# Gated-delta mixer: order and row width of the first loads, bank of the key-query products, engine of a level eviction, and place of the out-projection

### What does this kernel compute?

```python
def chunk_gated_delta(q, k, v, g, beta, s0):   # CHUNK = 64, float32
    ...
    gcum = jnp.cumsum(g, axis=-1)
    incl = jnp.tril(jnp.ones((CHUNK, CHUNK), dtype=bool))
    strict = jnp.tril(jnp.ones((CHUNK, CHUNK), dtype=bool), -1)
    diff = gcum[..., :, None] - gcum[..., None, :]
    decay = jnp.where(incl, jnp.exp(jnp.where(incl, diff, 0.0)), 0.0)
    k_beta = k * beta[..., None]
    v_beta = v * beta[..., None]
    a_low = jnp.where(strict, jnp.einsum('bhnid,bhnjd->bhnij', k_beta, k) * decay, 0.0)
    lmat = a_low + jnp.eye(CHUNK, dtype=f32)
    rhs = jnp.concatenate([v_beta, k_beta * jnp.exp(gcum)[..., None]], axis=-1)
    sol = lax.linalg.triangular_solve(lmat, rhs, left_side=True, lower=True, unit_diagonal=True)
    u_vals, w_keys = sol[..., :DV], sol[..., DV:]
    att = jnp.einsum('bhnid,bhnjd->bhnij', q, k) * decay
    q_dec = q * jnp.exp(gcum)[..., None]
    k_tail = k * jnp.exp(gcum[..., -1:] - gcum)[..., None]
    g_tail = jnp.exp(gcum[..., -1])
    xs = tuple(jnp.moveaxis(t, 2, 0) for t in (u_vals, w_keys, q_dec, att, k_tail, g_tail))

    def step(S, inp):
        u_n, w_n, qd_n, att_n, kt_n, gt_n = inp
        v_new = u_n - jnp.einsum('bhck,bhkv->bhcv', w_n, S)
        o_n = jnp.einsum('bhck,bhkv->bhcv', qd_n, S) + jnp.einsum('bhij,bhjv->bhiv', att_n, v_new)
        S = S * gt_n[..., None, None] + jnp.einsum('bhck,bhcv->bhkv', kt_n, v_new)
        return S, o_n

    s_fin, o = lax.scan(step, s0.astype(f32), xs)
    o = jnp.moveaxis(o, 0, 2).reshape(B, H, T, DV)
    return o, s_fin
def gdn_out(o, z, o_gain, w_out):
    B, H, T, DV = o.shape
    o = o.transpose(0, 2, 1, 3)
    zf = z.reshape(B, T, H, DV).astype(jnp.float32)
    o = o * lax.rsqrt(jnp.mean(o * o, axis=-1, keepdims=True) + RMS_EPS) * o_gain.astype(jnp.float32) * jax.nn.silu(zf)
    return o.reshape(B, T, H * DV).astype(z.dtype) @ w_out

def first_block(...):                          # D_MODEL 1024, SEQ 256, CTX_LEN 256, 8 heads of 128
    ...
        mod = c_act @ w_mod[i] + b_mod[i]
        sh_m, sc_m, gt_m, sh_f, sc_f, gt_f = [t[:, None, :] for t in jnp.split(mod, N_MOD, axis=-1)]
        u = modulate(rmsnorm(h, norm_mix_g[i]), sh_m, sc_m)
    ...
            uc = modulate(rmsnorm(hc, norm_mix_g[i]), mod_c[0], mod_c[1])
        if kind == MIXER_GDN:
            y, yc = gated_deltanet(u, uc, gdn_w_in[j], gdn_conv_w[j], gdn_a_log[j], gdn_dt_bias[j],
                                   gdn_o_gain[j], gdn_w_out[j], ctx_carry)
    ...
        h = h + gt_m * y
        h = h + gt_f * ec_moe(modulate(rmsnorm(h, norm_ffn_g[i]), sh_f, sc_f),
                              moe_w_router[i], moe_w_gate[i], moe_w_up[i], moe_w_down[i])
    ...
    return rmsnorm(h, final_g)
```

### Which lines change?

- The four early slabs of `w_mod` are cut by rows of the weight (two row blocks, 2048 columns) and no longer by columns (eight row blocks, 512 columns), and summed over the slabs in the bank. Masks, gate weights and gate constants are loaded behind the first head's key weights. The weights of head 4 are loaded ahead of the writing of the first inverses.
- The first key projection waits for `uT` chunk by chunk; chunks 6 and 7 are transposed into banks 1 and 2.
- The key-query products and the modulation rows go to bank 7, not to bank 4, and no longer wait for `bv`; VectorE makes `v_rows` before the next key convolution, and reads the products in a step of its own (`products_kept`), in the levels behind the 32-wide evictions.
- The first 32-wide eviction (`G32`) goes from VectorE to ScalarE, `Y` is loaded before `X`, and the wait for `X` stands behind the first product.
- Of the out-projection, heads 0 to 3 are made ahead of the output transposes of pair 2, and heads 4 and 5 behind them.
- The first expert slab is loaded only once the last 64-wide product is made.

```diff
--- before.py
+++ after.py
@@ -246,6 +246,11 @@
                     done = {0: "qz_ps", 1: "k_ps", 2: "v_ps", 3: "qz_ps"}[j]
                     sp.wait_ge(hd.sem[done], hd.at(h - 1, done))
                 sp.dma_start(wh[:, :, j, :], w_in[:, :, j * D + h * P:j * D + (h + 1) * P]).then_inc(s_w[j], 16)
+                if h == 0 and j == 1:
+                    sp.dma_start(wab[:], w_in[:, :, 4096:4128]).then_inc(s_ab, 16)
+                    sp.dma_start(alog[:], a["gdn_a_log"].rearrange("o d h -> o (d h)").to_broadcast((P, 16))).then_inc(s_ab, 16)
+                    sp.dma_start(dtb[:], a["gdn_dt_bias"].rearrange("o d h -> o (d h)").to_broadcast((P, 16))).then_inc(s_ab, 16)
+                    sp.dma_start(masks[:], a["const"][:, N_SHARED:, :]).then_inc(s_ab, 16)
 
         def mod_slab(h):
             if h > 0:
@@ -276,22 +281,22 @@
             sp.wait_ge(s_inw, 32 * (p + 1))
             if p > 0:
                 sp.wait_ge(pr.sem["vn_ps"], pr.at(p - 1, "vn_ps"))
-            blocks_loaded(sp, p, 0)
+            blocks_loaded(sp, p, 1)
             if p not in (0, PAIRS - 1):
-                blocks_loaded(sp, p, 1)
+                blocks_loaded(sp, p, 0)
 
         for n in range(EARLY_MOD):
-            env.load(sp, n, w_mod[:, :, n * 512:(n + 1) * 512])
-            if n == 1:
-                sp.dma_start(masks[:], a["const"][:, N_SHARED:, :]).then_inc(s_ab, 16)
-                sp.dma_start(wab[:], w_in[:, :, 4096:4128]).then_inc(s_ab, 16)
-                sp.dma_start(alog[:], a["gdn_a_log"].rearrange("o d h -> o (d h)").to_broadcast((P, 16))).then_inc(s_ab, 16)
-                sp.dma_start(dtb[:], a["gdn_dt_bias"].rearrange("o d h -> o (d h)").to_broadcast((P, 16))).then_inc(s_ab, 16)
+            env.load(sp, n, w_mod[:, 2 * n:2 * n + 2, 0:2048])
         head_weights(0)
         mod_slab(0)
         for h in range(1, HEADS):
-            head_weights(h)
-            mod_slab(h)
+            if h != 4:
+                head_weights(h)
+            if h == 3:
+                mod_slab(h)
+                head_weights(h + 1)
+            else:
+                mod_slab(h)
             if h == 2:
                 sp.dma_start(env.wr[:], a["moe_w_router"][0].rearrange("(k p) n -> p k n", p=P)).then_inc(s_wr, 16)
             if h % 2 == 0:
@@ -304,6 +309,9 @@
         sp.wait_ge(hd.sem["mod_ps"], HEADS)
         sp.dma_start(ring[:, 4, :].rearrange("p (k n) -> p k n", k=KC), w_out[:, :, 512:1024]).then_inc(s_wo[1], 16)
         blocks_out(PAIRS - 1)
+        sp.wait_ge(s_xl, 128 * PAIRS)
+        sp.wait_ge(s_yl, 128 * PAIRS)
+        sp.wait_ge(pr.sem["Y64_ps"], pr.at(PAIRS - 1, "Y64_ps"))
         env.moe_prefetch(sp, 3, 4)
 
         sp.wait_ge(pr.sem["oT"], pr.at(PAIRS - 1, "oT"))
@@ -346,13 +354,18 @@
 
         def xn_transposed(k):
             for t in range(4):
-                i = nc.tensor.transpose(ps[(0, 1, 2, 3, 5, 6, 0, 1)[k]][:, t * P:(t + 1) * P], xrow[:, t, k * P:(k + 1) * P], ident)
+                i = nc.tensor.transpose(ps[(0, 1, 2, 3, 5, 6, 1, 2)[k]][:, t * P:(t + 1) * P], xrow[:, t, k * P:(k + 1) * P], ident)
             i.then_inc(pre.next("xnT_ps"), 1)
 
         pe.wait_ge(pre.sem["c_act"], 1)
         for n in range(EARLY_MOD):
             pe.wait_ge(env.full[n], 16)
-            groups(ps[4], n, n).then_inc(env.slab_free, 1)
+            w = ring[:, n, :].rearrange("p (k n q c) -> p k q n c", k=2, n=4, q=4)
+            for kk in range(2):
+                for q in range(4):
+                    i = nc.tensor.matmul(ps[4][32 * q:32 * q + 32, :], cact[:, 2 * n + kk, :], w[:, kk, q], start=(n == 0 and kk == 0), stop=(n == EARLY_MOD - 1 and kk == 1),
+                                         skip_group_check=True)
+            i.then_inc(env.slab_free, 1)
             if n < 2:
                 for k in range(3 * n, 3 * n + 3):
                     if k < 4:
@@ -363,12 +376,14 @@
             i = nc.tensor.transpose(ps[7][:, n * P:(n + 1) * P], ktok[:, 0, 0, n, :], ident)
         i.then_inc(pre.next("modT_ps"), 1)
         for k in (6, 7):
-            pe.wait_ge(pre.sem["uT_d" if k == 6 else "uT_a"], 1)
+            pe.wait_ge(pre.sem["uT_a" if k == 6 else "uT_d"], k - 5)
             xn_transposed(k)
 
-        def project(out, j, tok0, start=True):
+        def project(out, j, tok0, start=True, waited=False):
 
             for k in range(KC):
+                if waited:
+                    pe.wait_ge(pre.sem["uT_a" if k % 2 else "uT_d"], k // 2 + 1)
                 i = nc.tensor.matmul(out, wh[:, k, j, :], uT[:, k, tok0:2 * T], start=(start and k == 0), stop=(k == KC - 1),
                                      skip_group_check=True)
             return i
@@ -380,7 +395,7 @@
                 got("kconv", h - 1)
             if scanned(h) is not None:
                 gotp("G64", scanned(h))
-            project(ps[0][:, :], 1, 0).then_inc(hd.next("k_ps"), 1)
+            project(ps[0][:, :], 1, 0, waited=(h == 0)).then_inc(hd.next("k_ps"), 1)
 
         def qz_projected(h):
 
@@ -420,7 +435,8 @@
 
             got("sq", h)
             if h:
-                got("length", h - 1)
+                got("att", h - 1)
+                got("modT", h - 1)
             if scanned(h) is not None:
                 gotp("oqb", scanned(h))
             for n in range(6):
@@ -436,8 +452,7 @@
 
             got("vsilu", h)
             if h:
-                got("att", h - 1)
-                got("modT", h - 1)
+                got("bv", h - 1)
             for t in range(4):
                 i = nc.tensor.transpose(ps[4][:, t * P:(t + 1) * P], vT[:, t * P:(t + 1) * P], ident)
             i.then_inc(hd.next("Tv_ps"), 1)
@@ -458,12 +473,12 @@
                 i = nc.tensor.matmul(ps[3][:, t * P:(t + 1) * P], kt[:, t * P:(t + 1) * P], kt[:, t * P:(t + 1) * P],
                                      start=(t == 0), stop=True, skip_group_check=True)
             i.then_inc(hd.next("kk_ps"), 1)
-            got("bv", h)
             got("mod_row", h)
+            got("length", h)
             for t in range(2):
-                nc.tensor.matmul(ps[4][:, t * P:(t + 1) * P], kt[:, T + t * P:T + (t + 1) * P], qt[:, t * P:(t + 1) * P],
+                nc.tensor.matmul(ps[7][:, T + t * P:T + (t + 1) * P], kt[:, T + t * P:T + (t + 1) * P], qt[:, t * P:(t + 1) * P],
                                  start=(t == 0), stop=True, skip_group_check=True)
-            nc.tensor.transpose(ps[4][:, T:T + P], mrow[:], ident).then_inc(hd.next("kq_ps"), 1)
+            nc.tensor.transpose(ps[7][:, 0:P], mrow[:], ident).then_inc(hd.next("kq_ps"), 1)
 
         def tail(h):
             v_tokens(h)
@@ -491,7 +506,6 @@
             hb, par = last_head(p), p % 2
             if p < PAIRS - 1:
                 tail(hb)
-            pe.wait_ge(s_xl, 128 * (p + 1))
             pe.wait_ge(s_yl, 128 * (p + 1))
             got("kconv", hb)
             for hh in range(2):
@@ -503,6 +517,7 @@
                                              start=True, stop=True, skip_group_check=True)
             i.then_inc(pr.next("G32_ps"), 1)
             gotp("G32", p)
+            pe.wait_ge(s_xl, 128 * (p + 1))
             if p == PAIRS - 1:
                 gotp("oT", p - 1)
             got("zsilu", hb)
@@ -543,6 +558,7 @@
             hb, par = last_head(p), p % 2
             gotp("Y64_a", p)
             gotp("Y64_d", p)
+            got("bv", hb)
             got("att", hb)
             got("modT", hb)
             got("argT", hb)
@@ -595,10 +611,8 @@
                 i = nc.tensor.matmul(ps[3][:, 0:EXPERTS], modT[:, 0, 24 + k:25 + k].to_broadcast((P, P)), env.wr[:, k, :], start=(k == 0), stop=(k == KC - 1))
             i.then_inc(rt.next("c_ps"), 1)
 
-        def projected_out(p):
-
-            gotp("oT", p)
-            heads = range(0, HEADS - 2)
+        def projected_out(heads):
+
             pe.wait_ge(s_wo[0], 16)
             for m in range(KC):
                 if m == 4:
@@ -606,11 +620,10 @@
                 w = ring[:, NR - 1 if m < 4 else 4, :].rearrange("p (k n) -> p k n", k=KC)
                 for k in heads:
                     i = nc.tensor.matmul(ps[4 + m // 2][:, (m % 2) * T:(m % 2 + 1) * T], w[:, k, (m % 4) * P:(m % 4 + 1) * P], oT[:, k, :],
-                                         start=(k == heads[0] and m % 2 == 0), stop=(k == heads[-1]), skip_group_check=True)
-                i.then_inc(s_h1, 1)
-
-        pe.wait_ge(pre.sem["uT_d"], 4)
-        pe.wait_ge(pre.sem["uT_a"], 4)
+                                         start=(k == 0 and m % 2 == 0), stop=(k == HEADS - 3), skip_group_check=True)
+                if heads[-1] == HEADS - 3:
+                    i.then_inc(s_h1, 1)
+
         k_projected(0)
         pe.wait_ge(s_ab, 16 * 4)
         for k in range(KC):
@@ -646,11 +659,15 @@
                 square_sums(h)
                 mod_late(h)
                 head(h + 1, h)
+            elif p == PAIRS - 2:
+                gotp("oqb", p)
+                projected_out(range(0, HEADS - 4))
```

(33 more changed lines are left out.)

### What did one profiled run look like?

How to read it: one execution, slowest core, us unless ns; L and a number is a source line. 1 busy time by engine, 2 the same in 40 slices (tenths; PEclk the granted TensorE clock), 3 DMA queues, 4 the chain that set the end, 5 groups by cost and what they waited for, 6 DMA issues and landing times.

```text
span 3063.2 us, 34578 instructions
## 1 busy us (share of the span) xinstructions
PE 2571.3 (84%) x15483; PEld 1843.4 (60%) x15483; DVE 573.0 (19%) x1327; ACT 428.6 (14%) x881; POOL 151.3 (5%) x274
## 2 busy tenths in 40 slices
PE   6978878656665565556999999999999999999999
PEld 4666574211211221112888777888888886788888
DVE  2455533000000000001100533110010024231000
ACT  3333322000000000000100135110010012430100
POOL 0253240000000000000000000000000000000000
PEclk9988988877777878778999999999999999999999
DMA  7434328999999999999534333344344343434330
GB/s 237 145 84 125 109 64 355 416 416 415 418 418 417 416 418 418 416 417 407 196 115 162 130 112 143 138 139 150 138 165 144 118 165 111 150 110 165 138 129 36
DMA packets 253313, 686.47 MB, mean 224 GB/s; under 512 B 36684, under 2 KB 73965, under 8 KB 220397
## 3 DMA queue, kind: packets, MB, share of 16 engines
q1 hardware_dynamic: 248813, 683.74, 59.2%
q10 hardware_dynamic: 4352, 0.53, 0.1%
HBM read 680.04 MB, written 4.19 MB: 223 GB/s over the span
## 4 chain that ended last, share of the span: by engine, by line
PE 64%; DMA 28%; DVE 2%; SPq 2%; ACT 1%; POOL 1%; issue 1%; ACTq 0%; DVEq 0%
PE bank L1648 22%; PE bank L1673 10%; DMA slab_ring<-in_moe_w_gate 9%; PE bank L1774 8%; DMA slab_ring_more<-in_moe_w_gate 7%; DMA slab_ring<-in_moe_w_down 6%; DMA slab_ring_more<-in_moe_w_down 5%; PE bank L372 3%; PE bank L1633 3%; PE bank L1697 3%; PE bank L1298 2%; PE bank L1717 2%; PE bank L1837 1%; SPq L1212 1%; PE bank L1734 1%
## 5 line engine op out<-in xcount | busy, mean ns | idle before, releaser
L1648 PE MATMUL bank<-layer_uT,slab_ring 128*128 128x256 f32 x2560 | 553.2, 379 | 0.0
L1648 PEld LDWEIGHTS bank<-layer_uT,slab_ring 128*128 128x128 f32 x2560 | 486.4, 190 | 66.1
L1298 PE MATMUL bank<-slab_ring,chosen_xT 128*32 128x512 f32 x1248 | 203.4, 787 | 138.3 <-DMA slab_ring<-in_moe_w_up 77.3
L1673 PE MATMUL bank<-ffn_hidden,slab_ring 128*128 128x256 f32 x1408 | 304.5, 379 | 0.0
L1673 PEld LDWEIGHTS bank<-ffn_hidden,slab_ring 128*128 128x128 f32 x1408 | 267.5, 190 | 36.4
L1774 PE MATMUL bank<-layer_uT,slab_ring 128*128 128x256 f32 x1024 | 235.4, 384 | 0.0
L1298 PEld LDWEIGHTS bank<-slab_ring,chosen_xT 128*32 128x32 f32 x1248 | 39.0, 127 | 290.5 <-DMA slab_ring<-in_moe_w_up 120.3
L1298 PE MATMUL bank<-slab_ring_more,chosen_xT 128*32 128x512 f32 x800 | 132.5, 796 | 93.1 <-DMA slab_ring_more<-in_moe_w_up 48.0
L1774 PEld LDWEIGHTS bank<-layer_uT,slab_ring 128*128 128x128 f32 x1024 | 191.1, 191 | 31.7 <-issue 7.7
L372 PE MATMUL bank<-uT,slab_ring 128*128 128x512 f32 (+1 forms) x384 | 146.5, 536 | 1.2 <-DVE uT L848 1.2
L1298 PE MATMUL bank<-slab_ring,beaten_then_hidden 128*32 128x256 f32 x1216 | 97.3, 481 | 56.4 <-DMA slab_ring<-in_moe_w_down 50.2
(11 more groups left out here) (373 smaller groups left out, 2538.7 us busy)
## 6 DMA issues: line engine op xcount, KB each, us to landing
slab_ring<-in_w_up SPq DMA_DIRECT2D x44, 2048.0 KB, 8.0
slab_ring<-in_moe_w_up SPq DMA_DIRECT2D x39, 2048.0 KB, 28.3
slab_ring<-in_moe_w_gate SPq DMA_DIRECT2D x39, 2048.0 KB, 26.5
slab_ring<-in_moe_w_down SPq DMA_DIRECT2D x38, 2048.0 KB, 28.4
slab_ring<-in_w_in SPq DMA_DIRECT2D x28, 2048.0 KB, 7.9
slab_ring_more<-in_moe_w_down SPq DMA_DIRECT2D x26, 2048.0 KB, 30.8
slab_ring_more<-in_moe_w_gate SPq DMA_DIRECT2D x25, 2048.0 KB, 27.3
slab_ring_more<-in_moe_w_up SPq DMA_DIRECT2D x25, 2048.0 KB, 28.2
```

Source lines behind the costliest of these rows:

```text
L1298: ins = nc.tensor.matmul(out[32 * c:32 * c + 32, 0:cols], x, slot_of((q * EXPERT_SLABS + i) % NRE).rearrange("p (k n) -> p k n", k=2 if co ...
L1648: i = nc.tensor.matmul(bank[:, (j % 2) * T:(j % 2 + 1) * T], w[:, k * 512 + j * P:k * 512 + (j + 1) * P], x[:, k, :], start=(j % 2 == 0 an ...
L1673: i = nc.tensor.matmul(ps[4 + m // 2][:, (m % 2) * T:(m % 2 + 1) * T], w[:, (k - k0) * D + m * P:(k - k0) * D + (m + 1) * P], hid[:, k, :] ...
```

### How long did it take before?

| | before |
|---|---|
| median of 3 runs | 3067.54 us (3066.99 to 3073.14) |
| profiled execution | 3065.0 us, span 3063.2 us |
| PE busy | 2571.3 us (84%) |
| DVE busy | 573.0 us (19%) |
| ACT busy | 428.6 us (14%) |
| POOL busy | 151.3 us (5%) |
| DMA | 686.47 MB, mean 224 GB/s |

### What did the forecast say?

Up to about 470 us one chain through all engines bounds the kernel, then expert weights stream at full DMA rate. Gains of 15.8 us up to pair 3's inverses plus 3 us for its pause sum to 18.8 us: 3048.7 us, range 3041 to 3057.

### What happened to the run time?

The kernel now needs 1.1% less time.

| | before | after |
|---|---|---|
| median | 3070.34 us of 4 runs (3066.99 to 3075.38) | 3037.89 us of 4 runs (3033.88 to 3039.90) |
| ratio to before | | 0.9894, 95% interval 0.9876 to 0.9912 |
| profiled execution, its span | 3065.0 us, 3063.2 us | 3037.34 us, 3035.5 us |

The kernel is 32.5 us faster by the medians and 27.7 us by the two traces; the interval holds both (27 to 38 us). The forecast was 18.8 us. Engine sums hardly moved: these are waits, slow clocks and pauses that went away.

The account below looks back on a forecast made before the run.

Parts of the forecast that it names:

- the terms for the start: Up to the first key projection: masks and gate weights moved 1.3 us, wider rows 1, projection chunk by chunk 1.2; 3.7 us.
- for the heads: Heads 0, 4, 6: new bank removes the wait before the key-query products, 6.8 us; value rows before key convolution, 0.9 us.
- the block loads of pair 0: Levels of pair 0: the 5.46 us ahead of the first product, block loads ScalarE issued late, shrink by 1.8 us.
- the three terms: Start: masks and gate weights out of the way 1.3 us, wider rows 1 us, first key projection chunk by chunk about 1.2 us.
- The values ahead of the key convolution: Heads: value rows made ahead of the key convolution give the first inverses 0.9 us.
- Pairs 1 to 3: Levels: 64-wide product 2.6 us sooner in pairs 1 and 2; in pair 3 inverses set the start, pause gives 3 us.
- the terms of the sum: Block loads before pair 3's inverses move only with the A blocks: 3.7 + 6.8 + 0.9 + 1.8 + 2.6 = 15.8 us.
- The pause of 3.8 us in pair 3: Pair 3: the 3.76 us pause in which the first expert slab loads should mostly go, 3 us.
- The way to slower: ScalarE, with the first level's eviction added, late in every pair; held-back expert slab delays the stream 5 us; 3074 us, slower 0.03.

### Why was the prediction wrong: direction and end right, the sum of the early waits too small?

**The main cause.** The kernel got 32.5 us faster by the medians (27.7 us by the two profiled executions), not 18.8. More than half comes from the wait for VectorE's scaled values in the heads, which went because VectorE now makes them earlier: with the key-query products back in bank 4 behind these values, and the values made late again, the kernel took 3055.7 us against 3037.9, which is 17.8 us; with the bank alone put back it took 3038.6 us. By the trace about 9.4 us of it are the waits, 3.0 to 3.2 us in each of three heads; 3.4 us are query projections that ran partly at 1.2 GHz behind such a wait, 5.14 us for 3.46; and 5.0 us are block loads of the first pair that ScalarE issued 2 us late, behind its work for head 3, and into a 2 MB load: the last took 8.9 us to land, against 2.5 at most in the changed kernel. The start undone (the slabs by columns, the masks ahead, the first key projection behind all of `uT`) cost 5.9 us. The 8.8 us that remain weren't isolated: the out-projection and the weights of head 4, each put back alone, cost nothing. The traces put 2.4 us in the levels of pair 1 and 5.0 between the last A blocks and the 64-wide product of pair 3. So the two steps that failed are the terms for the start (3.7 us) and for the heads (7.7 us, or 9.5 with the block loads of pair 0, against 17.8), both too small, and what failed in them is the same: the slow clock behind an idle PE, and in the heads also the late block loads, weren't priced.

**The start: mis-sized.** I forecast 3.7 us for the start: 1.3 for masks out of the way, 1 for wider rows, 1.2 for the key projection that follows its inputs. The last early slab was summed 3.8 us earlier, and the wait behind it became 1.6 us shorter. That is 5.4 us, where the three terms came to 3.5 and not to the 3.7 I wrote. The DMA rate from 20 to 24 us was 424 GB/s after and 354 before; how much of that is the wide rows and how much the masks moved away, no run separates. What I left out is the clock. Before, the granted clock was 0.53 and 0.61 from 40 to 48 us, behind a stretch in which PE was mostly idle (2.8 us busy from 32 to 40), and the first key projection took 8.9 us, against 6.9 after; behind it the twelve small matmuls ahead of the second key projection took 2.46 us, against 1.29. So the kernel after is 9.1 us ahead at the second key projection. With five matmuls put into those idle times of the kernel before, and nothing else changed, it took 7.1 us, and the A blocks of head 1 came 5.0 us earlier. The Trainium skill (TensorE: Matmul & The Clock Gate, Part 1: The HAM clock gate) says that the gate sets the clock by how busy the array has been lately, with 1.2 and 2.4 GHz as its two rates; the trace agrees, with 8.9 against 7.1 us.

**The heads: the wait right, the part that removes it wrong, the size too small.** I wrote that the new bank takes the wait of 2.4 us away, in three heads on the path, 6.8 us. On the path each cost 3.0 to 3.2 us, since the mean of all eight waits took in short ones off it. And the bank isn't needed: with the products back in bank 4 and only the values made earlier the kernel took 3038.6 us, as with both. The values ahead of the key convolution, which I priced at 0.9 us for another reason (the first inverses; the traces show 0.2), already remove the wait: PE reaches the key-query products 2.2 us after it starts the transposes of the values, at 105.8 us in head 1, and the values are done at 105.6. Whether the bank would do it without the earlier values wasn't tried. The slow clock behind the waits wasn't in the sum. The Trainium skill (TensorE: Matmul & The Clock Gate, HAM oscillation — how this bites in real kernels) describes waits between groups of matmuls that send each next group back to the slow clock; here it happened behind waits of about 3 us, but not behind each: the query projection behind head 4's wait took 3.46 us in the kernel before and 5.14 us with the two parts undone.

**Pair 0: right place, too small, and linked to the heads.** I gave 1.8 us to block loads that ScalarE issued late. They were 1.7 us behind SyncE's, and one then took 5.6 us to land, with 512 KB weight loads issued from 183.0 us on. From the A blocks of head 1 to the first product of the levels the gain was 5.0 us; a new pause of 1.7 us within these levels takes 1.9 back, so that 3.1 are left. The gain hangs on the earlier values: with these and the bank undone ScalarE was 2 us late again, though `Y` was still loaded before `X`, and with the bank alone undone it was on time. Moving the weights of head 4 back behind the block loads, with ScalarE on time, cost nothing (3034.0 us). So being late is what costs here; that the traffic sets how much fits the rows, but no run has late loads without traffic.

**Pairs 1 to 3: close.** The 64-wide product of pair 1 gained 2.4 us (forecast 2.6). That of pair 2 gained 2.3, which then goes into the wait for the inverses, as forecast. GpSimd's inverses set the start of the last levels, as forecast, and moved with the A blocks: these came 25.5 us earlier, the last block loads 26.3, where the terms of the sum gave 15.8. The out-projection, 22.8 us of matmuls in pieces, had no term of its own in the sum, and put back in one piece it cost nothing (3035.6 us): the split only moved PE's idle time. The pause of 3.8 us in pair 3 went (forecast 3 us): the steps from the 32-wide to the 64-wide product take 4.3 us and not 7.8.

**The way to slower: didn't happen.** I had named ScalarE, late with its extra eviction, and the expert slab held back. Neither shows a cost. The stretch from the last output transposes to the end is 2599.2 us and was 2597.2, which is the 2 us given back of 29.8, but in the other five kernels that hold the slab back it was 2594.8 to 2600.7.

**What stays open.** Five of the traces have the start of the changed kernel, and their first key projection took 6.9, 7.6, 8.5, 7.5 and 8.6 us, the second beginning between 69.3 and 72.8 us (78.4 in the kernel before, so 5.6 to 9.1 us earlier). How much clock the new start saves is thus a matter of the run, and the trace of the changed kernel is the best of the five. The Trainium skill says that the number of slow matmuls at a kernel's start varies from run to run (TensorE: Matmul & The Clock Gate, Part 1: The HAM clock gate); these five, of kernels that differ only behind their start, agree. That the trace with the start undone is 8.8 us behind at the end of the mixer, and the medians only 5.9, fits this: it's compared with the best of the five.

### What carries over to other kernels?

A short wait on the critical path can be worth more than its length: price it with the slow clock behind it, and with what the delay makes another engine issue late. Before giving a product another bank, look whether its operand can simply be made earlier, in the time in which the waiting engine has other work. And before filling a wait, ask which chain sets the next start: work put ahead of something that waits for another chain gives nothing.

### What did the runs show of the hardware?

Small loads that were issued late, behind or beside large ones, landed late: the 32 KB block loads of pair 0 took 2.0 to 2.2 us in the median; the slowest took 2.2 to 2.6 us in the five traces with both engines on time, 4.3 with ScalarE 0.7 us late, 5.6 with 1.7 us, and 8.9 with 2.0 us. In these rows the profile calls the wait for them "issue".

The pause in pair 3 of the kernel before (435.06 us, 3.76 us) stands within a run of 32-wide matmuls whose inputs were there, while the first expert slab was loading. A packet of the instruction queue lies between 436 and 437 us, ahead of PE's going on at 438.8 (DMA view of that microsecond: queue, packets, MB, share of the 16 engines):

```profile
q8 instruction: 1, 0.02, 6.2%
```

That PE waited for instructions there, behind the slab's traffic, fits, and fits its absence once the slab is held back; no run isolated it. The pauses of pair 0 look alike: in the changed kernel such a packet lies between 175.5 and 176.0 us and PE goes on at 178.06, and in the three other kernels with a pause there (1.70, 0.95 and 1.14 us) PE also goes on 2 to 3 us behind a packet. With the start undone the packet comes only at 189.5 us, behind these matmuls, and there is no pause; with the two parts of the heads undone it comes at 181.5, while PE waits for the late blocks anyway.

Useless matmuls in idle times brought what follows forward: with five of them the first key projection took 7.1 us and not 8.9, and the levels of the first pair came 7.5 us earlier. The time of the whole kernel didn't show it.
